# Two recurrent layers, a routed expert layer and a short convolution on one core: the output projections taken into the recurrent turns

## What was changed

The projection behind each loop is cut by heads. The rows of `w_out` that belong to the heads of turn p-1 are folded into turn p: four half units W0 to W3 in an RWKV turn, six (W0 to W5) in a DeltaNet turn, and again as many behind the last turn. Each fold makes four tiles' (or two tiles') worth of sums in banks 1 and 2 of `gp`, and DVE adds them into `x` at once (`folded1`, `folded2`); the next fold in these banks waits for that add. The feeds' sums all go to bank 0 (in DeltaNet one unit to bank 2), so that a unit's first half waits for the copy of the one before. The stream's order follows: RWKV F0 F1 W0 F2 F3 W1 F4 W2 F5..F11 W3; DeltaNet F0 F1 W0 F2 F3 W1 F4..F7 W2 F8..F13 W3 F14 F15 W4 F16 F17 W5 F18..F23. The loops over turns are written out, since each turn's folds read other heads.

In the inverse, DVE's mask of level lv+1 moves to directly behind the add of level lv, and splits and attention work follow in a `slot`. On TensorE the transposes of the attention's weights move from behind level 5 into level 6 (`dsa_turned`). In DeltaNet the inverse holds four half units in 14 places where it held three in 12, and between scores and softmax transposes stand F18 to F21 where F20 and F21 stood.

The diff, cut to its core (TensorE, then DVE):

```diff
+T1_AT = _consumed(2 * U_T1, [("F", 0), ("F", 1), ("W", 0), ("F", 2), ("F", 3), ("W", 1), ("F", 4), ("W", 2)] +
+                  [("F", n) for n in range(5, 12)] + [("W", 3)], RWKV_P, 12, 0, 4)
...
+FOLD2 = [(0, 2), (2, 2), (4, 4), (8, 2), (10, 2), (12, 4)]
...
-                    feed(n, i, U_T1, 6, EV_T1, tiles)
+                first = n % 2 == 0
+                if first and tiles[0] == 0:
+                    pe.wait_ge(s_evac[0], EV_T1[0] + 6 * i + n // 2)
+                half(gp[:, 0, 0:S], T1_AT[i, "F", n], 0, 0, h_hi, h_lo, [SUB * (n % 2) + t for t in range(SUB)],
...
+            def fold1(i, w, banks):
+                half([banks[t // 4][:, t // 2 % 2 * S:(t // 2 % 2 + 1) * S] for t in range(SUB)], T1_AT[i, "W", w], 0, 0, y_hi, y_lo,
+                     [(i - 1, DSA_H + i - 1)[t % 2] for t in range(SUB)], [t % 2 == 0 for t in range(SUB)],
+                     [t % 2 == 1 for t in range(SUB)])
+            def fold1_turn(i, w):
+                if i:
+                    pe.wait_ge(s_evac[1], EV_T1[1] + 4 * (i - 1) + w)
+                    pe.wait_ge(s_evac[2], EV_T1[2])
+                    fold1(i, w, (gp[:, 1, :], gp[:, 2, :]))
...
                 pe.wait_ge(s_y, Y_T1 + 2 * p)
+                fold1_turn(p, 0)
...
                 feed1(3, p, last)
+                fold1_turn(p, 1)
                 feed1(4, p, last)
...
+                fold1_turn(p, 2)
                 pe.wait_ge(sem("s_rw_R"), 2 * p + 1)
...
-                inverse(r_Y, r_Y, r_N, r_C, r_C, p, fill, lambda lv: dsa(lv, p))
+                inverse(r_Y, r_Y, r_N, r_C, r_C, p, fill, lambda: dsa_turned(p), lambda lv: dsa(lv, p))
...
+                fold1_turn(p, 3)
                 pe.wait_ge(sem("s_rw_yc2"), p + 1)
...
-            loop(pe, RWKV_P - 1, rwkv)
-            rwkv(RWKV_P - 1, True)
...
-            loop(pe, 4, lambda i: wout(i + 1))
...
+            pe.wait_ge(s_y, Y_T2)
+            for w in range(4):
+                pe.wait_ge(s_evac[1], EV_T1[1] + 4 * (RWKV_P - 1) + (w if w == 3 else 0))
...
-                feed2(20, i, last)
-                feed2(21, i, last)
+                for n in range(18, 22):
+                    feed2(n, i)
...
-            project(U_HOUT, EV_HOUT, 3, Y_SC)
...
+            def folded1(i, w, banks):
+                if i:
+                    dve.wait_ge(s_sub, T1_AT[i, "W", w] + 1)
+                    xs = x[:, 4 * w:4 * w + 4, :]
+                    V.tensor_tensor(xs, xs, banks.rearrange("p a (b c) -> p (a b) c", b=2), ALU.add).then_inc(s_evac[1], 1)
...
+            def masked(Y, N, it, lv):
+                dve.wait_ge(s_inv, 9 * it + lv + 1)
+                V.tensor_tensor(N, Y, bc(levels[:, lv, :], 4), ALU.mult).then_inc(s_blk, 1)
...
-                    between(lv)
...
+                    if lv < 6:
+                        masked(Y, N, it, lv + 1)
+                    slot(lv)
```

More of the change, by code:

```diff
@@ L471, in transposes, with inverse @@
                 ins.then_inc(s, 1)
-            def inverse(first, state, N, C, C0, it, fill, after=None):
+            def inverse(first, state, N, C, C0, it, fill, mid=None, after=None):
                 for lv in range(7):
@@ L889, in _, with feed2 @@
                     transposes([(pm[:, 0, c * P:(c + 1) * P], gb[:, c * P:(c + 1) * P]) for c in range(NT)], sem("s_ab_T"))
[L891 to L901, removed]
+            def feed2(n, i, tiles=(0, SUB)):
+                if (i, "F", n) not in T2_AT:
+                    return
+                j, first = n // 2, n % 2 == 0
+                bank = 2 if j == 10 else 0
+                if first and tiles[0] == 0:
+                    if bank:
+                        pe.wait_ge(s_evac[1], EV_T2[1] + 6 * i)
+                        pe.wait_ge(s_evac[2], EV_T2[2] + i)
+                    else:
+                        pe.wait_ge(s_evac[0], EV_T2[0] + 11 * i + min(j, 10))
+                half(gp[:, bank, 0:S], T2_AT[i, "F", n], 0, 0, h_hi, h_lo, [SUB * (n % 2) + t for t in range(SUB)],
+                     [first and t == 0 for t in range(SUB)], [not first and t == SUB - 1 for t in range(SUB)], tiles)
@@ L1180, in rwkv @@
                 feed1(1, p, last)
+                fold1(p, 0, last)
                 act.wait_ge(s_y, Y_T1 + 2 * p)
@@ L1209, in rwkv @@
                     A.activation(r_rhs[:, c, :], pm[:, 3, c * P:(c + 1) * P], ACT.Copy).then_inc(sem("s_rw_rhs"), 1)
+                    if c and not last:
+                        take1(4, p)
                     if c == 0:
@@ L1219, in rwkv @@
                 feed1(11, p, last)
+                if not last:
+                    take1(5, p)
+                fold1(p, 3, last)
                 act.wait_ge(sem("s_rw_yc"), p + 1)
@@ L1233, in _ @@
             A.preload_act_table_set(LN_EXP)
-            chain.loop(RWKV_P - 1, 2, rwkv)
-            chain.turn(2, lambda i: rwkv(i, True), RWKV_P - 1)
-            split(2 * U_WOUT + 2)
-            def wout(i, end=N_SUBS):
-                for j in range(3):
-                    ahead(U_WOUT + j, i, 3, end)
-                    act.wait_ge(s_evac[j], EV_WOUT[j] + 1 + i)
-                    square(3 * i + j)
-            loop(act, 4, wout)
-            wout(4, 2 * U_MOE)
-            act.wait_ge(s_evac[0], EV_AB[0])
-            square(15)
+            for p in range(RWKV_P):
+                chain.turn(2, lambda i: rwkv(i, i == RWKV_P - 1), p)
+            for w in range(4):
+                fold1(RWKV_P, w, True)
+                act.wait_ge(s_evac[1], EV_T1[1] + 4 * (RWKV_P - 1) + w + 1)
+                square(4 * w, 4)
             inverse_root(1)
@@ L1996, in _, with feed2, fold2, folded2 @@
             dve.wait_ge(sem("s_ab_tok"), 2)
-            def feed2(n, i, last):
-                if not (last and n >= 12):
-                    feed(n, i, U_T2, 12)
-            def delta(i, last=False):
+            def feed2(n, i, kind="F"):
+                if (i, kind, n) in T2_AT:
+                    split(T2_AT[i, kind, n] + 2)
+            def fold2(i, w):
+                feed2(w, i, "W")
+            def folded2(i, w, banks):
+                if i:
+                    dve.wait_ge(s_sub, T2_AT[i, "W", w] + 1)
+                    first, count = FOLD2[w]
+                    xs = x[:, first:first + count, :]
+                    V.tensor_tensor(xs, xs, banks.rearrange("p a (b c) -> p (a b) c", b=2), ALU.add).then_inc(s_evac[1], 1)
+            def folded2_turn(i, w):
+                folded2(i, w, gp[:, (1, 2, 1)[w % 3]:(2, 3, 3)[w % 3], :])
+            def delta(i):
                 for v in range(2):
```

461 lines of the change are left out of this document (293 added, 168 removed).

## The program it belongs to

```
# first block
h  = rms_norm(x, g_mix);  p = h @ w_in
y1 = dsa_mixer(q, k, v, q_idx, k_idx, w_idx)          # 8 heads of 128, top-k attention
y2 = rwkv7_mixer(r, d_w, k, v, d_a, d_g, ...)         # 16 heads of 64, a recurrence over the tokens
x  = x + concat(y1, y2) @ w_out
x  = x + hier_moe(rms_norm(x, g_ffn), ...)            # 4 groups of 4 experts
# second block
h  = rmsnorm(x, norm_w[0])
y  = concat(gated_delta_chunked(...), dilated_attention(...))   # 8 double heads + 8 heads of 128
x  = x + y @ hyb_w_out
x  = x + shortconv_layer(rmsnorm(x, norm_w[1]), ...)
```

## Baseline

| | us |
|---|---|
| median of 3 runs | 3404.0 |
| lowest and highest | 3399.53 and 3410.77 |
| profiled execution, its own time | 3401.54 |
| profiled execution, its span | 3399.8 |
| RWKV turns 1 to 6, in turn | 74.3 and 75.9 |
| projection behind the RWKV turns | 94.4 |
| DeltaNet turns 1 to 6, in turn | 107.0 and 108.0 |
| projection behind the DeltaNet turns | 140.0 |

### Profiler output for the unedited kernel

How to read it: one execution, slowest core, us unless ns; L and a number is a source line. 1 busy time by engine, 2 the same in 40 slices (tenths; PEclk the granted TensorE clock), 3 DMA queues, 4 the chain that set the end, 5 groups by cost and what they waited for, 6 DMA issues and landing times.

```text
span 3399.8 us, 59603 instructions
## 1 busy us (share of the span) xinstructions
PE 3102.0 (91%) x22592; PEld 2872.3 (84%) x22592; DVE 2021.8 (59%) x2817; ACT 1547.8 (46%) x2121; POOL 77.9 (2%) x98
## 2 busy tenths in 40 slices
PE   7988888869899999999798898989979899999998
PEld 6877777759799977777688888888869899999998
DVE  5766555544555688888555655656544555555544
ACT  4443333323444477767444443444424444444443
POOL 0000000001000000000000000000001000000001
PEclk9999999979999999999899999999989999999999
DMA  5422222204556699999333333334325455555554
GB/s 190 140 95 83 82 85 86 88 29 137 155 158 183 201 345 326 349 323 361 117 118 112 126 114 114 120 111 130 109 71 181 153 181 181 182 178 178 182 182 138
DMA packets 231154, 543.78 MB, mean 160 GB/s; under 512 B 16768, under 2 KB 98944, under 8 KB 231040
## 3 DMA queue, kind: packets, MB, share of 16 engines
q1 hardware_dynamic: 229664, 537.99, 47.8%
q0 software_dynamic: 656, 2.49, 0.2%
q10 hardware_dynamic: 720, 1.74, 0.1%
HBM read 540.05 MB, written 2.10 MB: 159 GB/s over the span
## 4 chain that ended last, share of the span: by engine, by line
PE 53%; issue 29%; DVE 11%; ACT 6%; DVEq 1%; POOL 0%; DMA 0%; ACTq 0%; POOLq 0%; SPq 0%
PE gp L431 14%; PE gp L432 14%; PE gp L433 14%; ACT w_hi L1050 3%; PE pm L484 2%; DVE arena L1690 2%; PE pm L478 2%; DVE w_lo L1516 1%; DVE arena L2018 1%; PE pm L470 1%; DVE arena L1535 1%; DVE arena L1681 1%; PE pm L970 0%; DVE h_both L1528 0%; PE pm L980 0%
## 5 line engine op out<-in xcount | busy, mean ns | idle before, releaser
L1516 DVE TENSOR_TENSOR w_lo<-stage,w_hi 128x1024 fp32r<-128x1024 f32 x1018 | 1238.7, 1224 | 923.7 <-ACT w_hi L1050 908.7
L1050 ACT ACTIVATE w_hi<-stage 128x1024 fp32r<-128x1024 f32 x1018 | 1071.5, 1057 | 860.0 <-PE gp L433 646.9
L431 PE MATMUL gp<-h_both,w_hi 128*128 128x256 f32 x4432 | 1301.4, 294 | 48.7 <-DVE w_lo L1516 19.7
L432 PE MATMUL gp<-h_both,w_hi 128*128 128x256 f32 x4432 | 1264.1, 285 | 0.0
L433 PE MATMUL gp<-h_both,w_lo 128*128 128x256 f32 x4432 | 1263.3, 285 | 0.0
L431 PEld LDWEIGHTS gp<-h_both,w_hi 128*128 128x128 f32 x4432 | 861.1, 194 | 72.7 <-issue 32.8
L432 PEld LDWEIGHTS gp<-h_both,w_hi 128*128 128x128 f32 x4432 | 861.5, 194 | 2.4 <-issue 1.7
L433 PEld LDWEIGHTS gp<-h_both,w_lo 128*128 128x128 f32 x4432 | 859.9, 194 | 0.0
L431 PE MATMUL gp<-y_both,w_hi 128*128 128x256 f32 x1024 | 292.2, 285 | 0.4 <-DVE y_both L1528 0.4
L432 PE MATMUL gp<-y_both,w_hi 128*128 128x256 f32 x1024 | 291.5, 285 | 0.0
L433 PE MATMUL gp<-y_both,w_lo 128*128 128x256 f32 x1024 | 291.4, 285 | 0.0
(11 more groups left out here) (468 smaller groups left out, 3451.8 us busy)
## 6 DMA issues: line engine op xcount, KB each, us to landing
stage<-in_stream SPq DMA_DIRECT2D x1018, 512.0 KB, 4.0
x<-in_x SPq DMA_DIRECT2D x4, 512.0 KB, 8.7
out<-arena SPq DMA_DIRECT2D x4, 512.0 KB, 2.6
arena<-in_lora POOLq DMA_DIRECT2D x8, 192.0 KB, 2.7
c<-in_c POOLq DMA_DIRECT2D x1, 896.0 KB, 4.8
c<-in_c ACTq DMA_DIRECT2D x1, 704.0 KB, 10.3
c<-in_c ACTq DMA_DIRECT2D x1, 640.0 KB, 7.8
vecs<-in_vecs ACTq DMA_DIRECT2D x1, 184.0 KB, 5.4
```

The costliest lines, as they stand in the source:

```text
L431: T.matmul(o, w_hi[:, slot, w], hi[:, k, :], start=first[t], stop=False)
L432: T.matmul(o, w_hi[:, slot, w], lo[:, k, :], start=False, stop=False)
L1050: A.activation(w_hi[:, slot, :], stage[:, k, :], ACT.Copy).then_inc(s_hi, 1)
L1516: V.tensor_tensor(w_lo[:, slot, :], stage[:, sub % SLOTS, :], w_hi[:, slot, :].bitcast(F32), ALU.subtract).then_inc(s_lo, 1)
```

## On the chip

Run time went down by 4.5%.

The changed kernel takes 3252.9 us (median of 4 runs, 3251.7 to 3253.7) where the kernel before takes 3405.2 in the same job: a ratio of 0.955, 95% interval 0.954 to 0.957, so 152 us faster. The forecast was 120 less, 3284, in a range of 3235 to 3350. The direction and the range hold, but the forecast's own part of it, 3260 to 3310, is missed by 7 us: the range holds since it was drawn to take in the rivals A and C. The size is a quarter larger than forecast, and two of the ways by which it was to come about turn out to be others.

The account below looks back on a forecast made before the run. TensorE was taken to bound the kernel, busy 3102 of 3399.8 us. RWKV -38 and DeltaNet -82, everything else nothing, summed to -120, on the median 3404 giving 3284; range 3235 to 3350, the forecast's own 3260 to 3310.

Parts of the forecast that it names:

- Rival A: Turns of both loops: folds hide almost whole, turns of 76.5 and 111.5 us, 3238 in all; chance 0.12.
- C: VectorE's queue decides: added splits and adds fall between steps TensorE waits for, turns 86 and 120, 3346 us; chance 0.14.
- That the gain is idle time in the turns, less the new waits: Projection matmuls only move into the turns; the gain is TensorE idle time filled, new waits its price: -120 us.
- the prediction's own signs: What would show the forecast: RWKV turns of 80 to 82 us, DeltaNet turns of 113 to 116, among others.
- Turns 1 to 6: Middle turns grow by the folds less idle time filled: RWKV +6.1 each, +37; DeltaNet +7 each, +42 us.
- The slow half unit's 2.3: DeltaNet turns: the half unit behind the softmax wait runs at the lower clock, 5.2 us instead of 2.9.
- W0's wait, 2.2: RWKV turn's start: the fourth fold's add delays W0's low half, so TensorE waits 2.2 us where 0.42 stood.
- The stretches behind the last turns, 22.1 and 25.5: From last turn to norm, RWKV 22.1 us and DeltaNet 25.5, replacing projection stages: -74.2 and -119.
- The last RWKV turn, +4: Four folds in 24.7 us of idleness, three at its front with little room; a third of 11.7 charged.
- The first RWKV turn, -5: No folds there, only the new order: 5 of its 12.1 idle us gained.
- Rival B: Feeds' single bank exposed at every unit: 125 units at 0.65 us, 81 us, giving 3365; chance 0.07.
- D: Each fold waits for the previous fold's add into x in VectorE's queue; 3 us each gives 3464; chance 0.05.

Follow-up runs that it names:

- e1: Kernel before with only the inverse's new order on VectorE and the attention's transposes in level 6, no folds: 3325.6 us, ratio 0.977.
- e7: Changed kernel with two VectorE moves in RWKV turns, W3's add earlier and the low half of the attention's y ahead of the split: 3241.2 us, ratio 0.953.
- e6: Changed kernel with seven edits at waits: e7's two, three banks in the first RWKV turn, others in last turns and tails: 3228.6 us, ratio 0.9485.
- e4: Changed kernel with fold W1 moved behind F4 in RWKV turns, so F4 directly follows F3 in the one bank: 3255.9 us.
- e3: Changed kernel with two half units, not four, between scores and softmax transposes, F20 and F21 behind the transposes: 3284.6 us, ratio 0.9645.

## Looking back

### Why the prediction was right, and where it was not

- *That the gain is idle time in the turns, less the new waits:* right as a sum, half wrong as a mechanism. In RWKV the idle time of the earlier trace rows was VectorE's order, and the order alone takes it away; the folds are then paid for almost whole. In DeltaNet folds do fill it. The prediction had reckoned the inverse's gain into "what idle time stays" and never asked what the turn would be with the order alone. Rival A's 3238 lies nearer than the forecast, 15 us off against 31, and its DeltaNet turn, 111.5, is near the measured 111.8, but in RWKV the turn, 78.6, lies between the two, and the folds there hardly hide. By the prediction's own signs, turns of 80 to 82 and 113 to 116, the forecast's turns didn't come.
- *Turns 1 to 6, the terms that were mis-sized:* +37 and +42 were +20 and +26, 33 us of the sum together. The idle time that stays was put at 5.0 and 2.7 and is 3.3 and 1.0; busy time at 76.2 and 111.8 and is 75.3 and 110.8. The DeltaNet turn, at 111.8, stands on the bound that the prediction had called "all filled". In RWKV most of the 0.9 of busy time lies in the folds, which add 11.0 to e1's 64.3 where 11.7 were reckoned; some 0.4 in a turn of either loop is that a matmul which follows a wait is shown longer (the inverse's 896 products averaged 294 ns and now 285). The slow half unit's 2.3 was read from one turn; in every other turn of the kernel before that half unit takes 4.2 us and not 5.2, so the mean is 1.8.
- *W0's wait, 2.2:* 0.98. The mechanism was right (the add ahead of the mix delays the split), but VectorE's steps at the turn's start moved up by about as much as the add takes, because the head's y is finished 0.7 us earlier behind L665's counterpart and the short gaps between the steps of the loop, 0.5 in all, are gone. e7, in which the wait is gone, shows that the rest was the add.
- *The stretches behind the last turns, 22.1 and 25.5:* 28.1 and 31.1. Of the steps the closing one was mis-sized: from the last fold's end to the norm the 4.2 and 4.0 were 8.7 and 9.2. The prediction counted add, square and sum, and overlooked GpSimd's serial sums (1.6 of the 4.05 before L475 behind RWKV), the next stage's split ahead of the last add on VectorE (in the 5.05 behind DeltaNet, where GpSimd ends 0.6 us before), and that TensorE itself sums what GpSimd leaves: from 791.53 to the norm at 796.20 it is 4.7 us, ten matmuls mostly 0.43 apart at the lower clock level, where behind the last square of before it was two and 0.7. Behind RWKV the first wait, 3.9, is 4.59 since the add of the last turn's W3 stands behind the y (in e7, where it stands ahead, 3.42), and the fourth fold's 1.31 was not in the sum.
- *The last RWKV turn, +4:* to the start of its last product (L665 in the kernel before) it took 68.4 and takes 65.8. With few feeds the inverse is a chain there too, and the order shortens it: in e1, with no fold at all, it is 61.3. So the folds cost 4.5 there, near the 4 charged, and the order's 7.1 had been left out.
- *The first RWKV turn, -5:* -4.1, near for another reason: the order gives 7.5 (e1) and not 5, and the single bank, which the sum had at nothing, takes 3.3 back. With three banks there (e6) the turn is 71.3.
- *Rival B and its rule:* right where nothing lies between two units (0.47 to 2.86 in the first turn, 0.7 a turn in e4), and idle elsewhere, as argued. The rule of the Trainium skill ("Perfetto Trace Analysis", Optimizing Tensor Performance, Matmuls) on rotating banks agrees with these rows; a fold in other banks does the same service as a rotation.
- *The rule on weight loads* (the Trainium skill, "Perfetto Trace Analysis", Identifying the Most-Contended Engine): by it 16.8 us of an RWKV turn of the kernel before were free. With the order alone the turn has 68.0 - 57.5 = 10.5 by that measure and 3.7 by matmuls, and the folds' 11.0 us made it grow by 10.6. Here the matmul rows told what could be filled.
- *Rivals C and D:* in a middle turn no row of TensorE waits for an add into x, and of the 4.8 us that C put on an RWKV turn the 0.98 and 0.81 came. D's mechanism shows in the last RWKV turn, where W1 waits for the add of W0, which stands in VectorE's queue behind steps of the recurrence, and behind it (1.31):

```profile
716.19 0.58 PE L451 MATMUL gp<-y_both,w_hi 128*128 128x256 f32 x1 [2.94 <-DVE x L1779]
```

### What to carry to other kernels

Before work is moved into a gap, ask what makes the gap: where it is another engine's order, mending that order takes the gap away for nothing, and what was to fill it is then paid in full, as in RWKV here, until its own new waits are mended too. So cost a change of two parts as four kernels, neither, either and both. And at the end of a stage follow the sum of the norm through every queue that it passes, the slow engine's as well.

### What the runs showed of the hardware

Waits of TensorE up to 0.98 us in the changed kernel's middle turns left the clock alone (granted clock 1.00 in those windows), while a wait of 2.83 was followed by 3.4 us at the lower level in e3, and those of 4.02 to 4.04 in the kernel before by some 5 us in one turn and 3 in the next. The longest wait alone doesn't tell: the RWKV turns of before all have the same waits, none over 1.66, and their granted clock is 1.00 and 0.98 in turn. The lower level doesn't begin with the first matmul after the wait: behind the 4.59 us at 772.67 two starts lie 0.43 and 0.40 behind the ones before them, and the next one 0.65.

GpSimd's add of 128 x 256 took 0.73 us and came every 0.91 behind the last RWKV turn, where VectorE's add of that size, from a bank into x, took 0.41 us in the projection of before. Beside a split on VectorE GpSimd's add took longer: in the changed kernel the 43 adds that lay beside none, or for 0.14 us at most, took 0.72 to 0.75 us, the six beside one for 0.7 took 1.30, and the five beside one for 0.9 or more took 1.49 to 1.81 (the 1.54 at 2525.95 is beside the split at 2525.68).
